# Gate and up projections of a SwiGLU as seven half-block products instead of eight (one level of Strassen)

## What was changed

Two tiles of 128 D_FF columns are taken together, and gate and up of a pair are two steps: 22 steps in all. In a step the weights fall into four blocks (model half by column tile) and the normalised rows into four (model half by row half of 544). Seven products of a weight block, or of a sum or difference of two, with a block of rows, or of a sum or difference of two, give the four result blocks. Each product is 4 matmuls deep in two row quarters of 272, so a step issues 7 x 2 x 4 = 56 matmuls. GpSimd forms five weight sums per step (5 x 128 x 512 elements) into eight buffers; VectorE and GpSimd form the sums and differences of the rows once. The products go through four PSUM slots of two banks. ScalarE writes the first two products of a step into the result blocks in SBUF (four copies of 544 elements), VectorE adds the other five (eight operations of 544 elements). Silu then runs on a whole pair in SBUF, and so does the product with up. The loops of the stage are unrolled, the weights of a step are one load of 1 MB, two steps deep, and three buffers of the rest of the phase now share one arena: the first load of w_down starts after three products of the last step, and the loads of w_ple_gate and w_ple_proj move behind the stage.

The diff, cut to its core (of what is removed only a part is shown; the listing above has all of it):

```diff
+MINUS, PLUS = -1, 1
+PRODUCT_INTO = {1: (("11", PLUS), ("22", PLUS)), 2: (("21", PLUS), ("22", MINUS)), 3: (("12", PLUS), ("22", PLUS)),
+                4: (("11", PLUS), ("21", PLUS)), 5: (("12", PLUS), ("11", MINUS)), 6: (("22", PLUS),),
+                7: (("11", PLUS),)}
+SUM_OF = {1: ("11", PLUS, "22"), 2: ("21", PLUS, "22"), 5: ("11", PLUS, "12"), 6: ("21", MINUS, "11"),
+          7: ("12", MINUS, "22")}
...
+    STEPS = FF_TILES
+    ORDER = (2, 5, 1, 7, 6, 3, 4)
+    LAST_ORDER = (1, 7, 6, 2, 5, 3, 4)
+    SLOTS, SUMS = 4, 8
...
+        for s in range(self.STEPS):
+            order = self.LAST_ORDER if s == self.STEPS - 1 else self.ORDER
+            begun = set()
+            for m in order:
+                ops = [(c, sign, c not in begun) for c, sign in PRODUCT_INTO[m]]
+                begun |= {c for c, _, _ in ops}
+                by_act = all(new for _, _, new in ops)
+                self.product_no[s, m] = len(self.products)
+                self.products.append((s, m, by_act, ops))
...
-    BLOCKS = [(0, 363), (363, 726), (726, LIVE)]
-    TB = len(BLOCKS)
+    HALF, QUARTER = LIVE // 2, LIVE // 4
+    KH = KO // 2
+    pairs = Pairs()
...
+        arena = sb("arena", [P, 17408])
+        wdA = arena[:, 0:5632]
+        wdB = arena[:, 5632:11264]
+        wpg0 = arena[:, 11264:15360].rearrange("p (k n) -> p k n", k=KO)
+        wpp = arena[:, 15360:17408].rearrange("p (k n) -> p k n", k=2)
+        moved = {m: arena[:, i * KH * HALF:(i + 1) * KH * HALF].rearrange("p (k r) -> p k r", k=KH)
+                 for i, m in enumerate((1, 7, 6))}
+        raw = arena[:, 6528:10624].rearrange("p (u k f) -> p u k f", u=2, k=KO)
+        summed_w = arena[:, 10624:10624 + pairs.SUMS * KH * P].rearrange("p (u k f) -> p u k f", u=pairs.SUMS, k=KH)
+        sil = arena[:, 14720:14720 + 2 * LIVE].rearrange("p (f r) -> p f r", f=2)
...
+        halves = {"1": slice(0, KH), "2": slice(KH, KO)}
+        rows_in = {"1": slice(0, HALF), "2": slice(HALF, LIVE)}
+        hn = {i + j: hnT[:, halves[i], rows_in[j]] for i in "12" for j in "12"}
+        moving = {1: moved[1], 2: hn["11"], 3: hn["12"], 4: hn["21"], 5: hn["22"], 6: moved[6], 7: moved[7]}
+        def product(q):
+            return B[:, 2 * (q % pairs.SLOTS):2 * (q % pairs.SLOTS) + 2, 0:QUARTER]
+        def weights(s, block):
+            i, j = block
+            return raw[:, s % 2, halves[j], P * (int(i) - 1):P * int(i)]
+        def stationary(s, m):
+            if m in SUM_OF:
+                return summed_w[:, pairs.sum_no[s, m] % pairs.SUMS, :, :]
+            return weights(s, {3: "11", 4: "22"}[m])
+        def result(s, block):
+            f, rows = int(block[0]) - 1, rows_in[block[1]]
+            to = sil if s % 2 == 0 else actT[:, s - 1:s + 1, :]
+            return to[:, f, rows].rearrange("p (b r) -> p b r", b=2)
...
+                def load_w(s):
+                    if s >= 2:
+                        sp.wait_ge(product_done, pairs.step_end(s - 2))
+                    sp.dma_start(raw[:, s % 2, :, :], D[("w_gate", "w_up")[s % 2]].rearrange("(k p) n -> p k n", p=P)
+                                 [:, :, 2 * P * (s // 2):2 * P * (s // 2 + 1)]).then_inc(w_at[s % 2], 16)
...
+                for s in range(2, pairs.STEPS):
+                    load_w(s)
+                last_step = pairs.STEPS - 1
+                sp.wait_ge(product_done, 1 + max(pairs.product_no[last_step, m] for m in moved))
                 load_down(0)
...
-                sp.wait_ge(up_done, TB * FF_TILES)
+                sp.wait_ge(product_done, pairs.step_end(last_step))
...
+                def sum_weights(n):
+                    s, m = pairs.sums[n]
+                    pool.wait_ge(w_at[s % 2], 16 * (s // 2 + 1))
+                    if n >= pairs.SUMS:
+                        old = pairs.product_no[pairs.sums[n - pairs.SUMS]]
+                        pool.wait_ge(product_done, old + 1)
+                    a, sign, b = SUM_OF[m]
+                    nc.gpsimd.tensor_tensor(stationary(s, m), weights(s, a), weights(s, b),
+                                            ALU.add if sign == PLUS else ALU.subtract).then_inc(w_summed, 1)
                 for t in range(TILES):
                     first(t)
+                    if 3 <= t < 7:
+                        for n in range(2 * t - 6, 2 * t - 4):
+                            sum_weights(n)
+                pool.wait_ge(hnT_at, 2 * TILES)
+                nc.gpsimd.tensor_tensor(moved[6], hn["11"], hn["12"], ALU.add).then_inc(moved6_at, 1)
+                for n in range(8, len(pairs.sums)):
+                    sum_weights(n)
...
+                for s in range(pairs.STEPS):
+                    if s == FIRST_OVER + 1:
+                        act.wait_ge(h_stored[0], 16 * (LAST // 2 + 1))
+                        act.wait_ge(h_stored[1], 16 * (LAST // 2))
+                    for q in range(pairs.step_end(s - 1), pairs.step_end(s)):
+                        _, m, by_act, ops = pairs.products[q]
+                        if by_act:
+                            act.wait_ge(product_done, q + 1)
+                            if s >= 2:
+                                act.wait_ge(act_at, s // 2)
+                            for block, sign, _ in ops:
+                                nc.scalar.activation(result(s, block), product(q), ACT.Copy, scale=float(sign))\
+                                    .then_inc(begun_at, 1)
+                    if s % 2 == 0:
+                        act.wait_ge(accumulated, pairs.dve_after[pairs.step_end(s) - 1])
+                        nc.scalar.activation(sil[:, :, :], sil[:, :, :], ACT.Silu).then_inc(silu_at, 1)
...
+                dve.wait_ge(hnT_at, 2 * TILES)
+                nc.vector.tensor_tensor(moved[1], hn["11"], hn["22"], ALU.add).then_inc(moved_at, 1)
+                nc.vector.tensor_tensor(moved[7], hn["21"], hn["22"], ALU.add).then_inc(moved_at, 1)
+                dve.wait_ge(moved6_at, 1)
+                nc.vector.tensor_tensor(hn["12"], hn["12"], hn["22"], ALU.subtract).then_inc(moved_at, 1)
+                dve.wait_ge(moved_at, 2)
+                nc.vector.tensor_tensor(hn["21"], hn["21"], hn["11"], ALU.subtract).then_inc(moved_at, 1)
+                written = {}
+                for s in range(pairs.STEPS):
+                    if s == FIRST_OVER + 1:
+                        dve.wait_ge(h_stored[0], 16 * (LAST // 2 + 1))
+                        dve.wait_ge(h_stored[1], 16 * (LAST // 2))
+                    for q in range(pairs.step_end(s - 1), pairs.step_end(s)):
+                        _, m, by_act, ops = pairs.products[q]
+                        if by_act:
+                            for block, _, _ in ops:
+                                written[block] = None
+                            continue
+                        dve.wait_ge(product_done, q + 1)
+                        if any(written.get(block, 0) is None for block, _, _ in ops):
+                            dve.wait_ge(begun_at, pairs.act_after[q])
+                        n = pairs.dve_after[q] - len(ops)
+                        for block, sign, new in ops:
+                            if new:
+                                ins = nc.vector.tensor_copy(result(s, block), product(q))
+                            else:
+                                if written[block] is not None:
+                                    dve.wait_ge(accumulated, written[block])
+                                ins = nc.vector.tensor_tensor(result(s, block), result(s, block), product(q),
+                                                              ALU.add if sign == PLUS else ALU.subtract)
+                            ins.then_inc(accumulated, 1)
+                            n += 1
+                            written[block] = n
+                    if s % 2:
+                        dve.wait_ge(silu_at, s // 2 + 1)
+                        dve.wait_ge(accumulated, pairs.dve_after[pairs.step_end(s) - 1])
+                        pair = actT[:, s - 1:s + 1, :]
+                        nc.vector.tensor_tensor(pair, sil[:, :, :], pair, ALU.mult).then_inc(act_at, 1)
...
+                ready = {2: (hnT_at, 2 * 5), 5: (hnT_at, 2 * TILES), 1: (moved_at, 1), 7: (moved_at, 2),
+                         6: (moved6_at, 1), 3: (moved_at, 3), 4: (moved_at, 4)}
+                def gate_up(q):
+                    s, m, _, _ = pairs.products[q]
+                    if q < len(pairs.ORDER):
+                        pe.wait_ge(*ready[m])
+                    if m in SUM_OF:
+                        pe.wait_ge(w_summed, pairs.sum_no[s, m] + 1)
+                    else:
+                        pe.wait_ge(w_at[s % 2], 16 * (s // 2 + 1))
+                    if q >= pairs.SLOTS:
+                        old = q - pairs.SLOTS
+                        if pairs.products[old][2]:
+                            pe.wait_ge(begun_at, pairs.act_after[old])
+                        else:
```

(95 more changed lines are left out.)

## What the kernel has to compute

```python
def rmsnorm(x, g):
    xf = x.astype(F32)
    y = xf * lax.rsqrt(jnp.mean(xf * xf, axis=-1, keepdims=True) + RMS_EPS)
    return (y * g.astype(F32)).astype(x.dtype)
...
        h = h + y_mix @ W['w_out'][i]
        hn = rmsnorm(h, W['g_ffn'][i])
        h = h + (jax.nn.silu(hn @ W['w_gate'][i]) * (hn @ W['w_up'][i])) @ W['w_down'][i]
        gate = jax.nn.sigmoid(rmsnorm(h, W['g_ple'][i]) @ W['w_ple_gate'][i])
        h = h + gate * (p[i] @ W['w_ple_proj'][i])
```

## Baseline

| | before |
|---|---|
| median of three runs | 2948.78 us |
| the profiled execution, first to last instruction (span) | 2947.9 us |
| TensorE matmul busy over the span | 2639.1 us, 90% |
| VectorE / ScalarE / GpSimd busy over the span | 1129.2 / 667.6 / 401.7 us |
| from 1818 to 2457 us: TensorE busy, of 639 us | 639.00 us |
| from 1818 to 2457 us: VectorE / ScalarE / GpSimd busy | 35.36 / 30.73 / 0.00 us |
| granted TensorE clock from 1807 to 1818 us, from 1818 to 2457 us | 0.84, 1.00 |
| one 128 x 128 weight load in this stage | 190 ns |
| load of one quarter of w_down (2816 KB), issue to landing | 16.4 us |

### Its profile

The page is one execution under the profiler, slowest core; times in us unless marked ns, Lnnn a source line. Parts: engine busy times, 40 slices in busy tenths (PEclk is TensorE's granted clock), DMA queues, the critical chain, the costliest instruction groups (busy, mean ns, idle before and its releaser), DMA issues. The chain is left out here.

```text
span 2947.9 us, 34270 instructions
## 1 busy us (share of the span) xinstructions
PE 2639.1 (90%) x13744; PEld 1708.8 (58%) x13764; DVE 1129.2 (38%) x2070; ACT 667.6 (23%) x1356; POOL 401.7 (14%) x425
## 2 busy tenths in 40 slices
PE   6999999485799996887587599999999999999998
PEld 4555544143678884555364355666666667888743
DVE  0689999252567753785352022000000000000133
ACT  3222211142345543774232001000000000000011
POOL 2000000103444431300266100000000000000000
PEclk9999999595999997997899799999999999999999
DMA  7111111711355544208799723111111112110011
GB/s 262 48 39 47 43 37 41 210 32 45 102 172 148 165 132 155 92 17 324 251 362 354 260 92 129 43 28 43 29 42 34 37 28 100 40 40 31 11 36 35
DMA packets 171253, 304.84 MB, mean 103 GB/s; under 512 B 50072, under 2 KB 121944, under 8 KB 168826
## 3 DMA queue, kind: packets, MB, share of 16 engines
q1 hardware_dynamic: 138802, 169.65, 18.4%
q0 software_dynamic: 25904, 98.19, 8.9%
q10 hardware_dynamic: 6408, 35.08, 3.7%
HBM read 262.23 MB, written 67.77 MB: 112 GB/s over the span
## 5 line engine op out<-in xcount | busy, mean ns | idle before, releaser
L1044 PE MATMUL m_B<-m_big,m_wdB 128*128 128x363 f32 (+1 forms) x2112 | 646.0, 469 | 3.2 <-issue 3.2
L1044 PEld LDWEIGHTS m_B<-m_big,m_wdB 128*128 128x128 f32 x2112 | 401.2, 190 | 247.1 <-issue 4.8
L482 PE MATMUL i_psM<-i_w,i_xnT 128*128 128x462 f32 (+2 forms) x1152 | 421.3, 525 | 2.3 <-ACT i_xnT L312 2.3
L482 PEld LDWEIGHTS i_psM<-i_w,i_xnT 128*128 128x128 f32 x1152 | 218.3, 192 | 193.5 <-issue 173.8
L906 DVE TENSOR_TENSOR m_actT<-m_wdB,m_B 128x363 f32 (+3 forms) x66 | 35.1, 532 | 604.1 <-PE m_B L1044 604.1
L798 ACT ACTIVATE m_wdB<-m_B 128x363 f32<-128x363 f32 (+1 forms) x66 | 31.2, 473 | 598.9 <-PE m_B L1044 598.9
L764 POOL TENSOR_TENSOR m_rstd<-m_ms,m_half 128x1 f32<-128x1 f32 x18 | 9.9, 551 | 1133.0 <-DVE m_ms L874 1133.0
L1086 PE MATMUL m_B<-m_wdA,m_actT 128*128 128x256 f32 x704 | 152.4, 380 | 0.8 <-DVE m_actT L906 0.8
L1086 PE MATMUL m_B<-m_wdB,m_actT 128*128 128x256 f32 x704 | 152.6, 380 | 0.0
L445 DVE MAX8 l_top<-l_work 128x8 f32<-128x384 f32 (+5 forms) x173 | 150.4, 869 | 5.8
L446 DVE MATCH_REPLACE8 l_work<-l_top,l_work 128x384 f32<-128x384 f32 (+5 forms) x173 | 147.1, 850 | 0.0
(11 more groups left out here) (419 smaller groups left out, 3566.4 us busy)
## 6 DMA issues: line engine op xcount, KB each, us to landing
b_Kp<-b_k SPq DMA_DIRECT2D x32, 512.0 KB, 11.9
b_Vp<-b_v SPq DMA_DIRECT2D x32, 512.0 KB, 14.3
o_bk<-b_k ACTq DMA_DIRECT2D x8, 2040.0 KB
o_bv<-b_v ACTq DMA_DIRECT2D x8, 2040.0 KB
m_wdB<-w_gate SPq DMA_DIRECT2D x22, 512.0 KB, 4.0
m_wdB<-w_up SPq DMA_DIRECT2D x22, 512.0 KB, 5.2
i_w<-w_in POOLq DMA_DIRECT2D x5, 1848.0 KB, 34.6
proj<-i_stage SPq DMA_DIRECT2D x40, 231.0 KB, 2.0
```

The lines of the kernel that those rows point to most:

```text
L482: mm = nc.tensor.matmul(psM[:, q % 2, 0:cols.stop - cols.start], xnT[:, t % RING, k, :], w[:, k, cols], start=(k == 0), stop=(k == KO - 1))
L1044: mm = nc.tensor.matmul(B[:, bank, 0:r1 - r0], wgu[:, i, u, k, :], hnT[:, k, r0:r1], start=(k == 0), stop=(k == KO - 1))
```

## Timing with the edit

The edit saved 2.3% of the run time.

The kernel takes 2876.11 us (median of 4 runs, 2873.59 to 2877.9) against 2948.59 us before: a ratio of 0.9765, 95% interval 0.975 to 0.978, or some 72 us less. The profiled execution of the changed kernel took 2876.66 us, with a span of 2874.9 us.

What follows compares the result with a forecast made beforehand. The prediction took TensorE, with cost following columns, to bound the gate and up stage. Removing 78.7 us of matmuls, less 2 us at the start and 3 us at the end, gave about 74 us net: 2,875 us, range 2,867 to 2,893.

Steps and rivals of the forecast that it cites:

- Price by columns: Gate and up matmuls: 0.83 ns per column plus about 3 ns, so 2,464 rows at 229.5 ns take 565.5 us, not 644.2.
- The added work hides: Steps of the stage: POOL's sums at 7.6 us and VectorE's work at most 8.3 us fit within 25.7 us.
- the strongest rival: Stage's 154 products each wait half a microsecond or more, or gaps lower the clock: about 2,960 us; chance of slower 0.03.
- The start: Stage start: second product waits for scaling of the last turned tile, about 1 to 2 us, perhaps at a lower clock.
- The end: Stage end: two accumulations and a 2,176-element product, about 4.0 us, replace a 0.54 us product: plus 3 us.
- a lower clock at the start: Start of the gate and up stage: the exposed 1 to 2 us perhaps runs at a lower clock; no separate size.
- The w_down load: Before the down projection: the first load has some 18 us for a landing that took 16.4 us, so may just fit.

## Review

### Why the prediction was right

The prediction was 2,875 us: 78.7 us of matmuls removed from the gate and up stage, about 2 us given back by waits at its start and 3 us at its end. The measured median is 2876.11 us. The main cause of the result is that the gate and up stage is bound by the columns that TensorE streams, and seven products stream an eighth fewer than eight: the matmuls of the stage went from 645.97 to 566.95 us, 79.0 us less, while everything else on the chain gave back 6.0 us net.

- **Price by columns.** The trace records each float32 matmul as two rows. The prediction took 305.0 ns for a row of 363 columns and 216.1 ns for one of 256 as two points of a line, and read 229.5 ns for 272 columns from it. Measured: 229.3 ns. The count of matmuls hardly matters here: there are 352 recorded rows more than before, an estimate of 1 us at the line's 3 ns per row. The page TensorE: Matmul & The Clock Gate of the Trainium skill, section Back-to-back issue gap, gives columns / 2.4 + 2.5 ns for one isolated matmul at full clock; if a recorded float32 row streams its columns twice, as the slope of 0.83 ns per column suggests, that makes an estimate of 229.2 ns, and the trace agrees (229.3). The same section of the Trainium skill says that this formula over-counts wide matmuls in a stream of weight loads and matmuls; these rows run in such a stream, and at 229.3 ns they show no such saving.
- **The cause is the eighth product, not the frame around it.** With pairs of tiles, unrolled loops, 1 MB weight loads and silu on whole pairs kept, but eight plain products, the kernel took 2952.33 us, 1.0015 times the kernel before (interval 1.000 to 1.003), at 229.2 ns a row. The new frame alone is worth nothing or costs a little.
- **The added work hides.** The prediction had GpSimd at 7.6 us and VectorE at 8.3 us of a step of 25.7 us. GpSimd's sum of 512 elements took 1.3 us for an estimated 1.52, VectorE's accumulation 0.72 for 0.73, its 2,176-element product 2.43 for 2.4. From the start of the fourth product to the end of the stage TensorE waited for neither, so the strongest rival, in which each of the 154 products waits half a microsecond or more, did not come about.
- **The start: size near, reason missed.** The prediction had 1 to 2 us, for the scaling of the last turned (transposed) row tile, and put 2 us into its sum. That wait was 0.8 us. A second one, 1.8 us, it did not have: VectorE's second sum of rows took 7.03 us, since GpSimd's sum of rows ran in between and shut it out. With GpSimd's sum put behind it, it took 2.42 us and the wait was gone. What the prediction lacked is that these sums, with all their operands in SBUF, ran one after the other on the two engines. The Trainium skill, page SBUF — State Buffer, section SBUF: two separate sides, says that a VectorE operation with two SBUF inputs and a GpSimd operation that reads SBUF each hold a shared pair of ports exclusively, for a whole instruction. The trace agrees: one after the other, 2.4 + 4.8 + 2.4 us = 9.6 us; the three in the changed kernel ended 9.4 us after the first began.
- **The end: the wait right, the clock behind it not in the sum.** About 4.0 us were forecast from the last product to the down projection, for two accumulations and the product of silu and up, and 3.96 us measured. What the sum lacked is what the idle time did next: the granted clock fell to 0.50, the lower of the two levels (1.2 of 2.4 GHz), and the first 352 recorded rows of the down projection took 79.00 us in place of 76.24. With the idle time filled by matmuls that nothing reads, the clock stayed at 1.00 and they took 76.24 us again. The prediction thought of a lower clock at the start, where the first 16 rows took 5.36 us, 1.7 us over the full-clock price; but they had lost as much before the change, 6.70 us for wider rows after the same wait of 3.2 us, 1.8 us over theirs.
- **The w_down load fitted.** The prediction gave the first load of w_down 18 us for a landing that had taken 16.4. It landed 10.2 us after its issue at 2363.67 us, well before the first down matmul at 2382.28 us, and TensorE's wait there ended with VectorE's product of silu and up, not with a load.

What the sum missed, 2.8 us of lower clock and 0.6 us more than forecast at the start, was covered by chance: the stage began 2.5 us earlier than in the profile before, behind code that was not touched. In three more profiles, of variants of the changed kernel, it began between 1804.65 and 1811.53 us, so a difference of a few us between the times of single runs shows nothing here.

### What to carry to other kernels

Where TensorE runs without a gap at full clock and its cost follows columns, an algorithm with fewer columns can pay nearly in full (here 79.0 us of 646 for an eighth of the columns), if the sums it needs fit into the idle time of other engines and the narrower tiles still cover the weight loads (here 190 ns under rows of 229 ns). Price it from two widths in the same trace. Count the idle time at the edges, and with it the lower clock that can follow: here 1.7 to 2.8 us after waits of 3.2 to 4.0 us. To credit the right part, build the new frame with the old arithmetic: here that kernel took 1.0015 times the time before, so the whole gain belongs to the eighth product.

### What the runs showed of the hardware that was not expected

- VectorE and GpSimd sums that both read two operands from SBUF ran one after the other, and the time that each waited shows as part of the instruction's own length: 7.03 and 7.04 us side by side, 2.42 and 4.80 us apart. VectorE's accumulations with one operand in PSUM were not slowed (719 ns in the kernel with GpSimd's sums, 720 ns without).
- 4.0 us without a matmul were followed by nearly 6 us at a granted clock of 0.50 to 0.52, for a loss of 2.76 us in the first 352 rows of the down projection. With 3.3 us idle (the kernel with eight plain products, which has one accumulation less before the down projection) the same rows took 77.93 us, a loss of 1.7 us. In the kernel with GpSimd's row sum later the same 4.0 us were followed by 0.66 to 0.74 and also cost only 1.7 us (77.93), so the loss after the same idle time varies from one profile to another. The 1.8 us wait at the start of the stage was followed by a granted clock of 1.00. Each of these is one profile.
